# Attention written as one list of steps: three places for query units, and the second group's keys and values made beside the first group's last tile

## What was changed

The steps of both groups form one list of 320. Three places hold query units, so that unit u+3 is made during phase u (a phase is the steps of two heads in one tile) and its rotation at the start of the next phase; unit 0 is made during the projections, units 1 and most of 2 beside the first group's keys and values. The second group's keys, sums of squares and values are made per head, 12 pieces each, beside steps of the first group's last tile (heads 0 to 2) and the second group's first tile (head 3). `m_P` has three buffers and `m_oT` one where there were four and two. Squares for the norm behind attention go from ScalarE to GpSimd, both tiles ahead of the end. At the start, GpSimd issues the first 8 weight loads without waiting, the first quarter of x is the first load, and the rotation table and the parameters come ahead of tables needed later.

The diff, cut to its core (the programs of ScalarE and VectorE follow the same lists):

```diff
+    m_P = place("m_P", [128, 3, 512], BF16)
+    m_sqk = place("m_sqk", [128, 1, 512], BF16)
     m_o = place("m_o", [128, 2, 4, 128], BF16)
-    m_oT = place("m_oT", [128, 2, 4, 512], BF16)
-    m_qn = place("m_qn", [128, 2, 2, 512], BF16)
-    m_qr = place("m_qr", [128, 2, 2, 512], BF16)
+    m_oT = place("m_oT", [128, 4, 512], BF16)
+    m_qn = place("m_qn", [128, 3, 2, 512], BF16)
+    m_qr = place("m_qr", [128, 3, 2, 512], BF16)
...
+                if tt == 2 and fc >= 4:
+                    for part in ((0,), (1, 2))[fc - 4]:
+                        pe_mla_qpart(L, 0, part, n % 8)
+                        n += 1
+                if tt == 3 and fc == 5:
+                    for head in range(2):
+                        pe_mla_qsum(L, 0, head, n % 8)
+                        n += 1
...
-    steps = [(it, hl, jb) for it in range(4) for hl in range(4) for jb in range(4 * it + 4)]
+    steps = [(G, it, hl, jb) for G in range(2) for it in range(4) for hl in range(4) for jb in range(4 * it + 4)]
     NS = len(steps)
+    step_no = {st: n for n, st in enumerate(steps)}
+    def phase_of(n):
+        G, it, hl, jb = steps[n]
+        return G * 8 + it * 2 + hl // 2
...
+    def q_pieces(n):
+        ph = phase_of(n)
+        i = n - phase_first[ph]
+        length = phase_last[ph] - phase_first[ph] + 1
+        out = []
+        if i == 0 and ph + 2 < 16:
+            out.append((ph + 2, 5))
+        if ph + 3 < 16:
+            out += [(ph + 3, j) for j, eighth in ((0, 1), (1, 2), (2, 3), (3, 5), (4, 6), (6, 7)) if eighth * length // 8 == i]
+        return out
+    def tile_before(G, it):
+        if it > 0:
+            return (G, it - 1)
+        return (0, 3) if G == 1 else None
+    def y_pieces(n):
+        G, it, hl, jb = steps[n]
+        r = n - step_no[(G, it, 0, 0)]
+        return [d for d in range(8) if tile_before(G, it) and 3 + d * (4 * it + 2) // 8 == r]
+    def kv_pieces(n):
+        G, it, hl, jb = steps[n]
+        if (G, it) == (0, 3) and hl > 0:
+            return {3: [(hl - 1, 'k', 0)], 4: [(hl - 1, 'v', 0)], 5: [(hl - 1, 'k', 1), (hl - 1, 's', 0)],
+                    6: [(hl - 1, 'v', 1)], 7: [(hl - 1, 'k', 2), (hl - 1, 's', 1)], 8: [(hl - 1, 'v', 2)],
+                    9: [(hl - 1, 'k', 3), (hl - 1, 's', 2)], 10: [(hl - 1, 'v', 3)], 11: [(hl - 1, 's', 3)]}.get(jb, [])
+        if (G, it) == (1, 0) and hl < 2:
+            return {0: [(3, 'k', 0)], 1: [(3, 'k', 1), (3, 's', 0)], 2: [(3, 'k', 2), (3, 's', 1)],
+                    3: [(3, 'k', 3), (3, 's', 2)], 4: [(3, 's', 3), (3, 'v', 0)], 5: [(3, 'v', 1)], 6: [(3, 'v', 2)],
+                    7: [(3, 'v', 3)]}[hl * 4 + jb]
+        return []
+    def tr_piece(n):
+        G, it, hl, jb = steps[n]
+        if jb != 2 or n < 4:
+            return None
+        return (G, it, hl - 1) if hl > 0 else tile_before(G, it) + (3,)
...
+    def pe_mla_kv1(L, hl, kind, tt):
+        if (hl, kind, tt) == (0, 'k', 0):
+            mla_w['kv'] = weight('mkv1')
+        b = misc((L, 1, kind, hl, tt))
+        if kind == 'k':
+            pe_mla_k(L, 1, hl, tt, b)
+        elif kind == 's':
+            pe.wait_ge(*sig['act_ksq'].at((L, 1, hl, tt)))
+            for blk in range(4):
+                mm = te.matmul(psum[:, b, blk:blk + 1], sqk(tt)[:, blk * 128:(blk + 1) * 128], ones[:, 0:1],
+                               start=True, stop=True)
+            mm.then_inc(*pe_up('pe_ks', (L, 1, hl, tt)))
+            free[b] = sig['dve_kt'].at((L, 1, hl, tt))
+        else:
+            for blk in range(4):
+                for c in range(2):
+                    mm = te.matmul(psum[:, b, blk * 128:(blk + 1) * 128], m_ckv(tt)[:, c, blk * 128:(blk + 1) * 128],
+                                   mla_w['kv'][:, c, 512 + hl * 128:512 + (hl + 1) * 128], start=c == 0, stop=c == 1)
+            mm.then_inc(*pe_up('pe_v', (L, 1, hl, tt)))
+            free[b] = sig['dve_v'].at((L, 1, hl, tt))
...
+    def first_pieces(i):
+        return {0: [(0, 6)], 1: [(0, 5)], 4: [(1, 0)], 6: [(1, 1)], 8: [(1, 2)], 10: [(1, 3)], 12: [(1, 4)], 15: [(1, 6)],
+                18: [(1, 5)], 20: [(2, 0)], 22: [(2, 1)], 24: [(2, 2)], 27: [(2, 3)], 29: [(2, 4)], 31: [(2, 6)]}.get(i, [])
+    def pe_mla_kv0(L):
+        mla_w['kv'] = weight('mkv0')
+        for i in range(32):
+            if i < 16:
+                take(i % 5)
+                pe_mla_k(L, 0, i // 4, i % 4, i % 5)
+            else:
+                pe_mla_v(L, i - 16)
+            if 2 <= i < 18:
+                pe_mla_ksum(L, i - 2)
+            for u, j in first_pieces(i):
+                pe_mla_qpiece(L, u, j)
...
     def pe_mla(L):
         pe_mla_in(L)
         misc_next[0] = 0
+        pe_mla_kv0(L)
+        pe_mla_s(L, 0)
+        pe_mla_s(L, 1)
+        for n in range(NS):
+            if n + 2 < NS:
+                pe_mla_s(L, n + 2)
+            pe_mla_pv(L, n)
+            G, it, hl, jb = steps[n]
+            if tr_piece(n):
+                pe_mla_tr(L, *tr_piece(n))
+            for d in y_pieces(n):
+                pe_mla_y(L, *tile_before(G, it), d)
+            for piece in kv_pieces(n):
+                pe_mla_kv1(L, *piece)
+            for u, j in q_pieces(n):
+                pe_mla_qpiece(L, u, j)
+            if steps[n] == (1, 3, 1, 8):
+                pe_norm(L + 1, 0, misc((L, 'norm', 0)), 'pool_sq')
+            if steps[n] == (1, 3, 3, 4):
+                pe_norm(L + 1, 1, misc((L, 'norm', 1)), 'pool_sq')
         pe_mla_tr(L, 1, 3, 3)
         for d in range(8):
             pe_mla_y(L, 1, 3, d)
-        pe_norm(L + 1, 1, 0)
...
+    def dve_mla_kv1(L, hl, kind, tt):
+        b = misc_bank[(L, 1, kind, hl, tt)]
+        if kind == 'k':
+            dve.wait_ge(*sig['act_ksq'].at((L, 1, hl, tt)))
+            dve.wait_ge(*sig['pe_s'].at((L, step_no[(0, 3, hl, 15)])))
+            ve.tensor_scalar(out=m_kn[:, hl, tt * 512:(tt + 1) * 512], in0=psum[:, b, :],
+                             scalar1=prm[:, P_KHN:P_KHN + 1], scalar2=None, op0=ALU.mult
+                             ).then_inc(*sig['dve_kn'].up((L, 1, hl, tt)))
+        elif kind == 's':
+            dve.wait_ge(*sig['pe_ks'].at((L, 1, hl, tt)))
+            ve.tensor_tensor(out=m_rt[:, 4 * tt:4 * tt + 4, hl], in0=psum[:, b, 0:4], in1=m_kr2[:, 4 * tt:4 * tt + 4],
+                             op=ALU.add).then_inc(*sig['dve_kt'].up((L, 1, hl, tt)))
+        else:
+            dve.wait_ge(*sig['pe_v'].at((L, 1, hl, tt)))
+            dve.wait_ge(*sig['pe_pv'].at((L, step_no[(0, 3, hl, 15)])))
+            ve.tensor_copy(out=m_v[:, 4 * tt:4 * tt + 4, hl, 0:128], in_=psum[:, b, :].rearrange("p (a d) -> p a d", a=4)
+                           ).then_inc(*sig['dve_v'].up((L, 1, hl, tt)))
...
+    def pool_squares(L, ti):
+        loads_until(pe_pos[('pe_s', (L - 1, step_no[(1, 3, 2 * ti, 0)]))])
+        pool.wait_ge(*sig['dve_qn'].at((L - 1, 15, 1)))
+        pool.wait_ge(*norm_sum_done(*norm_before[(L, ti)]))
+        x_ready(pool, L, ti)
+        for c in range(8):
+            x = xT[:, c, ti * 512:(ti + 1) * 512]
+            po.tensor_tensor(out=sq8[:, c, :], in0=x, in1=x, op=ALU.mult).then_inc(*sig['pool_sq'].up((L, ti, c)))
...
     def pool_program():
+        loads_until(-1)
         pool.wait_ge(*sig['const'].at('half'))
         pool.wait_ge(*sig['in_gtab'].at('done'))
         for s in range(2):
-            pool_ret(4 * s)
+            L = 4 * s
+            pool_ret(L)
+            pool_squares(L + 3, 0)
+            pool_squares(L + 3, 1)
         loads_until(None)
...
     def sp_program():
+        sp_x(0, 0, 0)
+        sy.dma_start(out=prm[:], in_=prm_d).then_inc(*sig['in_prm'].up('done', 16))
+        for part in range(1, 4):
+            sp_x(0, 0, part)
         sy.dma_start(out=r_t[:, 0, 0, 0:384], in_=misc_d).then_inc(*sig['in_misc'].up('done', 16))
-        sy.dma_start(out=prm[:], in_=prm_d).then_inc(*sig['in_prm'].up('done', 16))
-        for part in range(4):
-            sp_x(0, 0, part)
+        sp_rope(0, 0)
         sy.dma_start(out=gtab[:], in_=gtab_d).then_inc(*sig['in_gtab'].up('done', 16))
         sy.dma_start(out=rmask[:], in_=rmask_d).then_inc(*sig['in_rmask'].up('done', 16))
-        sp_rope(0, 0)
         for ti in range(1, 4):
```

More of the change, by code:

```diff
@@ L1094, in unit_after @@
[L1094 to L1100, removed]
+    step_no = {st: n for n, st in enumerate(steps)}
+    def phase_of(n):
+        G, it, hl, jb = steps[n]
+        return G * 8 + it * 2 + hl // 2
+    phase_first = {}
+    phase_last = {}
+    for number in range(NS):
+        phase_first.setdefault(phase_of(number), number)
+        phase_last[phase_of(number)] = number
@@ new lines, in unit @@
+    def unit(u):
+        return u // 8, u % 8 // 2, u % 2
+    def q_pieces(n):
[12 more added lines that the diff above has]
+        return (0, 3) if G == 1 else None
@@ L1105, in emit, with misc @@
     mla_w = {}
-    def misc(key):
-        b = 6 + misc_next[0] % 2
-        misc_next[0] += 1
+    def misc(key, bank=None):
+        b = bank
```

(182 more changed lines are left out.)

330 lines of the change are left out of this document (107 added, 223 removed).

## What the kernel has to compute

```python
for i in range(2):                          # x: (16, 2048, 1024) float32
    x = x + (retention, mla)[i](rms_norm(x, g))
    x = x + conv_ffn(rms_norm(x, ffn_norm[i]))

def mla(h):                                 # latent attention: 8 heads, 128 + 64 wide
    c_q, c_kv, k_rope = split(h @ w_in)     # 384, 256, 64
    q = rms_norm(rms_norm(c_q) @ w_qb)      # per head, then rope on the last 64
    k_nope, v = split(rms_norm(c_kv) @ w_kvb)
    k = rms_norm([k_nope, k_rope])          # per head, rope on the last 64
    p = softmax(q k^T / sqrt(192), masked by chunks of 64)
    return (p @ v) @ w_out
```

## The kernel as it stood

| | us |
|---|---|
| time, median of 3 runs (lowest, highest) | 4138.14 (4004.11, 4241.33) |
| profiled execution: time, span | 4002.22, 4001.0 |
| TensorE busy | 3796.5 (95% of the span) |
| VectorE, ScalarE, GpSimd busy | 2014.2, 1682.5, 352.4 |
| the span's chain of waits on TensorE, on VectorE | 88%, 5% |
| granted TensorE clock, all 8 cores | 0.985 to 0.987 |

### Profiler output for the unedited kernel

The page is one execution under the profiler, slowest core; times in us unless marked ns, Lnnn a source line. Parts: engine busy times, 40 slices in busy tenths (PEclk is TensorE's granted clock), DMA queues, the critical chain, the costliest instruction groups (busy, mean ns, idle before and its releaser), DMA issues.

```text
span 4001.0 us, 59542 instructions; the slowest of 8 cores (3990.7 to 4001.0 us)
## 1 busy us (share of the span) xinstructions
PE 3796.5 (95%) x20528; PEld 1821.7 (46%) x20528; DVE 2014.2 (50%) x2846; ACT 1682.5 (42%) x2553; POOL 352.4 (9%) x814
## 2 busy tenths in 40 slices
PE   6999999999979898999999999899999798989999
PEld 2444444444435454444444444344444354544444
DVE  3444446445366655535435444553544656555352
ACT  3444453223357675313234444432233576733130
POOL 1111110000000000000111111100000000000000
PEclk9999999999999999999999999999999899999999
DMA  6221224354410012456542212243443100033643
GB/s 154 48 48 38 48 43 69 61 90 65 86 38 23 22 22 36 67 118 125 97 112 48 59 38 43 43 78 65 85 76 63 38 22 22 17 53 61 133 70 86
DMA packets 90240, 251.16 MB, mean 63 GB/s; under 512 B 8288, under 2 KB 8672, under 8 KB 89952
## 3 DMA queue, kind: packets, MB, share of 16 engines
q0 software_dynamic: 56736, 183.79, 27.2%
q1 hardware_dynamic: 33216, 63.57, 4.9%
HBM read 414.31 MB, written 16.78 MB: 108 GB/s over the span
## 4 chain that ended last, share of the span: by engine, by line
PE 88%; DVE 5%; ACT 3%; issue 2%; DMA 1%; POOL 0%; ACTq 0%; DVEq 0%; SPq 0%; POOLq 0%
PE psum L497 15%; PE psum L512 15%; PE psum L490 15%; PE psum L657 10%; PE psum L644 5%; PE psum L729 5%; PE psum L1196 3%; PE psum L1149 3%; PE psum L1175 3%; PE psum L1177 2%; PE psum L1124 2%; PE psum L693 1%; DVE hT L471 1%; PE psum L707 1%; PE psum L1060 1%
## 5 line engine op out<-in xcount | busy, mean ns | idle before, releaser
L490 PE MATMUL psum<-hT,ring 128*128 128x512 bf16 x2816 | 641.6, 379 | 9.7 <-DVE hT L471 7.3
L497 PE MATMUL psum<-hT,ring 128*128 128x512 bf16 x2816 | 639.3, 380 | 0.0
L512 PE MATMUL psum<-f_u,ring 128*128 128x512 bf16 x2816 | 611.4, 379 | 0.0
L657 PE MATMUL psum<-ring,hT 128*128 128x512 bf16 x2048 | 482.1, 380 | 4.5 <-DMA ring<-wts 4.5
L1682 POOL DMA_DIRECT2D ring<-wts x394 | 213.5, 544 | 2851.9 <-PE psum L497 1137.9
L1402 ACT ACTIVATE m_P<-psum,m_rk 128x512 bf16<-128x512 f32 (+3 forms) x640 | 374.6, 620 | 151.3 <-PE psum L1180 86.1
L490 PEld LDWEIGHTS psum<-hT,ring 128*128 128x128 bf16 x2816 | 275.4, 98 | 347.7 <-issue 19.6
L497 PEld LDWEIGHTS psum<-hT,ring 128*128 128x128 bf16 x2816 | 276.2, 98 | 334.2 <-issue 4.1
L512 PEld LDWEIGHTS psum<-f_u,ring 128*128 128x128 bf16 x2816 | 275.3, 98 | 331.8
L544 ACT ACTIVATE f_s<-f_c 128x1024 f32<-128x1024 f32 x176 | 186.0, 1057 | 513.6 <-DVE f_c L581 513.6
L539 ACT ACTIVATE f_c<-psum,prm_s 128x1024 f32<-128x1024 f32 x176 | 211.9, 1204 | 400.8 <-PE psum L490 400.8
(11 more groups left out here) (131 smaller groups left out, 4009.9 us busy)
## 6 DMA issues: line engine op xcount, KB each, us to landing
ring<-wts POOLq DMA_DIRECT2D x258, 512.0 KB, 5.2
ring<-wts POOLq DMA_DIRECT2D x128, 352.0 KB, 4.6
xT<-xin SPq DMA_DIRECT2D x32, 512.0 KB, 17.7
r_cs<-rrope SPq DMA_DIRECT2D x32, 512.0 KB, 4.1
xout<-xT SPq DMA_DIRECT2D x32, 512.0 KB, 4.7
m_rope<-mrope SPq DMA_DIRECT2D x24, 512.0 KB, 4.1
ring<-wts POOLq DMA_DIRECT2D x8, 288.0 KB, 4.9
rmask_s<-rmask SPq DMA_DIRECT2D x1, 256.0 KB, 13.1
```

Of the source, the lines that this page charges most:

```text
L490: mm = te.matmul(psum[:, g0 + tt, :], w[:, c, 128:256], hT[:, T * 2 + tt, c, :], start=c == 0, stop=c == 7)
L497: mm = te.matmul(psum[:, g0 + 2 + tt, :], w[:, c, 0:128], hT[:, T * 2 + tt, c, :], start=c == 0, stop=c == 7)
L512: mm = te.matmul(psum[:, b, :], wo[kk // 11][:, kk % 11, :], f_u[:, kk, tt * 512:(tt + 1) * 512], start=kk == 0, stop=kk == NF - 1)
L657: mm = te.matmul(psum[:, b, :], hT[:, it, c, blk * 128:(blk + 1) * 128], ret_w[(which, 'ab'[c // 4])][:, c % 4, :], start=c == 0, stop=c == 7)
```

## On the chip

New time over old: 1.0177, so slower.

The change made the kernel slower: the ratio of the times after to those before is 1.0177, 95% interval 1.0148 to 1.0207, so whether it is slower by more than 2% is left open. The profiled execution took 4074.53 us (span 4073.3 us) against 4002.22 us before; 3918 us had been predicted, with a range up to 3975 us. Medians of four runs are higher on both sides (4192.3 against 4071.12 us), because some executions have a lower clock on one half of the chip; the ratio and all that follows use undisturbed ones.

What follows compares the result with a forecast made beforehand. TensorE was taken to bound the kernel, waiting behind chains of small work. Sum: 4002 - 86 (43 per sequence) - 8 (start) + 6 (value products) = 3914 us, stated as 3918, range 3865 to 3975.

Steps and rivals of the forecast that it cites:

- Some 50 us of idle time and lost clock per sequence, 35 of which come back.: Short tiles and key/value stretches: TensorE idle plus lower clock cost some 50 us per sequence; 35 estimated to come back.
- its three stretches: First and second groups' keys, values and first tiles: TensorE idle 16.7 + 5.0 + 12.6 us, clock up to 8.0 + 2.0 + 5.5.
- The strongest way to the other side: Banks 6 and 7 held; 48 key/value pieces per sequence each stop TensorE over 1 us, clock falls: about 4020 us.
- slower by over 2%: Whole kernel: outcome given chance 0.05, beside 0.50 for faster by over 2% and 0.45 for within 2%.
- VectorE becomes the limit in the first tiles.: First tiles: a unit costs VectorE near 8 us, a phase is 8 steps; so not all 50 us come back.
- 8 us at each tail by the earlier norm.: Tail of each sequence: moving the norm's squares earlier brings 8 us more, counted within 43 per sequence.
- 8 us at the start.: Kernel start: first product waits 32.2 us for weights; loads issued at once gain about 8 us.
- Values in 128-column products cost perhaps 6 us more.: Value pieces: making values in 128-column products adds perhaps 6 us to the kernel's time.

## Review

### Why the prediction was wrong

The main cause of the slowdown is that the second group's keys and values were spread over the attention steps, where every piece needs one of only two PSUM banks taken strictly in turn. With that block alone put back between the groups, the kernel took 4024.84 us instead of 4074.53: 49.7 of the 72.3 us. Taking ScalarE out of the way of a key's bank alone gave 27.2 us back (below); no run gave the dispersed pieces more banks, so the number of banks by itself is not tested.

- **"Some 50 us of idle time and lost clock per sequence, 35 of which come back."** This step failed: nothing came back, and the stretch with the second group's keys and values became 25.8 us longer in the first sequence. The prediction took the idle time of the block and of the short tiles as room that pieces could fill, and asked only whether VectorE had time for them. VectorE was busy for 78.66 of 137.60 us in the stretch with the dispersed pieces, so its time as a whole was not the limit; what TensorE waited for was the way of a bank through two engines, 36 us in 26 waits for the scaled keys m_kn over both sequences. TensorE works in order, so a piece whose bank is not back stops the scores behind it as well. Before, the block used five banks in turn and its chain ran on TensorE; after, the same products and units took 137.6 us where they had taken 111.8. One reading behind the 50 us was loose too: the second of its three stretches, from 1200 to 1250 us, holds none of the first group's first tile, which ended at 1200.0 us.
- **How a bank is held.** Each key product's bank went to ScalarE, behind an exponential, for a 0.61 us square and then to VectorE for 0.76 us: 2.3 us from the start of the exponential to TensorE's next piece. With VectorE scaling at once and ScalarE squaring the copy in SBUF, the kernel took 4047.31 us, 27.2 us less with the same number of operations; in the first sequence the stretch shrank from 137.6 to 122.1 us on seven of eight cores (128.3 us on the slowest). The Trainium skill, "PSUM — Partial Sum Buffer", section "PSUM bank collisions raise a hardware error", says that ScalarE and VectorE may not read the same partitions of a bank at the same time and must be kept apart by semaphores. The trace has them one after the other (square at 1381.01 us for 0.61 us, scaling at 1381.71); no run here lets them overlap.
- **The rest of the dispersal's cost**, some 22 us of the 49.7, is open but for one wait: once per sequence a query part waited 3.9 us for a bank whose key stood behind the six operations of a unit's rotation on VectorE, and this wait stayed when ScalarE squared the query parts from SBUF as well. That run took 4057.43 us, because squares that wait for VectorE's copies hold up ScalarE's squares of the first group's keys; in the stretch itself it gained 0 us in the first and 2 us in the second sequence over the key squares alone. The value copies, now all on VectorE, and the lower clock in this stretch (0.93 against 0.96) were not tried alone.
- **The strongest way to the other side** was named rightly in kind (48 pieces per sequence that each stop TensorE for over 1 us on banks 6 and 7, with the clock falling too) but given too little weight: its price of 4020 us was 54 us short, and "slower by over 2%" had a chance of 0.05. Its count was off: TensorE waited for a key piece's bank 26 times and not 96, but for up to 3.9 us.
- **"VectorE becomes the limit in the first tiles."** The direction was right. With units 1 and 2 made beside the first group's keys and values, the first exponential came at 1184.2 us instead of 1169.3, and VectorE was busy for 40.84 of the 50 us from 1150 on. The prediction subtracted too little for it: putting the units back to one phase ahead was worth 25.0 us with the dispersed pieces in place (24.2 us by the median core) and 14.2 us without them (7.1 us by the median core). With the early units TensorE also waited 20.6 us at output products for VectorE's transposed outputs m_oT, and still 20.5 us with the block alone put back; with the units put back too it was 0.3 us, although the one m_oT and the packed output products were still there.
- **Not in the sum:** output products packed into consecutive steps right behind the last transposition, with one m_oT and three m_P. The way to the other side names the two buffers, but no term prices them. Spreading the products again with the buffers of before was worth 9.0 us (4010.68 to 4001.69 us); how much of it is the spreading and how much the buffers was not tried.
- **"8 us at each tail by the earlier norm."** Right behind attention it came: 475.6 us instead of 485.6 from the last exponential to the end. But with the block, the units, the spread output products and the buffers put back, the last phase of attention (the last two heads of the last tile) took 34.0 us instead of 28.2, so most of it was given back; what was left of the change then measured 0.9994 (0.9982 to 1.0006) against the kernel before.
- **"8 us at the start."** Wrong, the first products ended 2.3 us later. With the eight weight loads issued at once beside x, the quarters of x's first tile were squared at 10.46, 19.40, 28.22 and 35.42 us, as they landed, instead of 9.90, 11.28, 14.08 and 17.79 us, and the product that had waited for weights then waited for x. Before, the first group of products ran from 32.16 to 38.20 us; after, it began at 14.63 us and ended at 40.45 us, as these lines of the timeline after show (start, us, what, idle before):

```profile
14.63 1.01 PE L646 MATMUL psum<-hT,ring 128*128 128x512 bf16 x2 [14.63 <-DMA ring<-wts]
20.04 1.01 PE L646 MATMUL psum<-hT,ring 128*128 128x512 bf16 x2 [4.40 <-DVE hT L864]
28.87 1.01 PE L646 MATMUL psum<-hT,ring 128*128 128x512 bf16 x2 [7.82 <-DVE hT L864]
36.07 4.38 PE L646 MATMUL psum<-hT,ring 128*128 128x512 bf16 x10 [6.19 <-DVE hT L864]
```

- **"Values in 128-column products cost perhaps 6 us more."** They do not: a piece of 8 such products that began at 1343.81 us was followed by the next product at 1344.26, 0.45 us later (0.44 or 0.45 us wherever TensorE did not wait behind such a piece), where in the block before 30 products of 512 columns took 6.51 us, 0.43 us a pair. Over 32 pieces that is under 1 us.

In sum, of the 72.3 us: 49.7 dispersed keys and values, 14.2 early units, 9.0 packed output products and smaller buffers, and -0.5 the start and the norm together, each as measured in this order of putting back, by the slowest core. By the median of the eight cores it is 54.3, 7.1, 8.5 and -0.1 of 69.8 us: the first share stays by far the largest, and the second and third are of one size.

### What to carry to other kernels

Before work is moved into the gaps of a full loop, count for each piece which buffer it needs and how long that buffer is away, through the queues of all engines that touch it; a gap on TensorE is filled only if the buffer is back before the next piece is due. A compact block with five banks can be cheaper than the same work spread over steps with two. A bank that two engines must read comes back sooner if the first copies it to SBUF and the second works on the copy; but the second engine then waits for the copy, and what stands behind in its own order waits with it. When two runs differ by some 10 us, compare all cores and not the slowest alone.

### What the runs showed of the hardware

Many short waits need not lower the granted clock. In the first group's tile 3 after the change TensorE was busy for 69.65 of 86.5 us, with many short waits (the longest 2.3 us), and the clock stayed at 1.00. In the next two stretches it was busy for 69% of the time, with waits of up to 3.9 us, and the clock was 0.85 and 0.71, a mix of 2.4 and 1.2 GHz; whether the longer waits or the lower busy share went with the fall, these rows do not tell. Kernel after, table by stretches:

```profile
1303.70:1390.20 86.50, 69.65 (x622) 41.31 (x621) 46.26 (x89) 54.23 (x97) 0.00 (x0) 1.00 0.02 7
1390.20:1423.60 33.40, 22.92 (x146) 10.98 (x142) 19.97 (x41) 9.59 (x20) 1.05 (x2) 0.85 0.09 15
1423.60:1441.30 17.70, 12.18 (x77) 7.11 (x76) 12.44 (x25) 8.12 (x17) 0.00 (x0) 0.71 0.26 63
```

The Trainium skill, "TensorE: Matmul & The Clock Gate", section "A second HAM failure mode: psum-queue depth-cycling", tells of a kernel whose short idle times between groups of products, from going through PSUM banks, made the clock swing; the last two lines agree with that, and the first shows a stretch with such waits in which it did not.

The same program need not get the same clock on every core. In one execution of the kernel with the key squares taken from SBUF, seven cores had 1.00 in the first group's tile 3 and 0.89 to 0.92 in the second group's tile 0 (76.7 to 76.8 and 45.3 to 45.4 us); the eighth had 0.98 and 0.79 and took 78.4 and 49.8 us. It was the slowest core, and so the one whose profile is read first.
